# Final gather of an MoE output: the lower-placed expert row of each token taken early, the last item's rows stored in two halves

**Profile.** One profiled execution on the slowest core, in us unless ns is written; L12 is line 12 of the kernel. 1 busy time (PEld: TensorE's weight loads), 2 busy tenths in 40 slices (PEclk: granted clock), 3 DMA queues, 4 the chain that ended last, 5 costly groups with the idle time before them and its releaser, 6 DMA issues.

```text
span 1749.1 us, 22277 instructions
## 1 busy us (share of the span) xinstructions
PE 1605.9 (92%) x8280; PEld 1357.1 (78%) x8280; DVE 1187.4 (68%) x965; ACT 962.0 (55%) x717; POOL 63.4 (4%) x106
## 2 busy tenths in 40 slices
PE   4799899999996997799999999999999999999992
PEld 2486789999995777688788788788787887887881
DVE  1445454444445464588788789788788887887885
ACT  1333243333324333477677677677677676776773
POOL 3002000000000010000000000000000000000001
PEclk9798999999998988899999999999999999999996
DMA  7688374444432825499999999999999999999993
GB/s 226 216 300 300 128 289 145 144 144 149 155 127 98 300 97 192 159 351 375 357 363 377 342 379 370 353 362 364 359 372 369 356 370 360 355 370 357 374 365 103
DMA packets 245798, 492.96 MB, mean 282 GB/s; under 512 B 9839, under 2 KB 11031, under 8 KB 245750
## 3 DMA queue, kind: packets, MB, share of 16 engines
q1 hardware_dynamic: 236912, 471.10, 74.7%
q0 software_dynamic: 6160, 19.42, 3.3%
q10 hardware_dynamic: 2694, 1.99, 0.4%
HBM read 482.46 MB, written 10.25 MB: 282 GB/s over the span
## 4 chain that ended last, share of the span: by engine, by line
PE 90%; DVE 5%; issue 2%; ACT 1%; POOL 1%; DMA 1%; DVEq 0%; POOLq 0%; ACTq 0%
PE ps L1380 19%; PE ps L1382 18%; PE ps L1381 18%; PE ps L1616 4%; PE ps L1617 4%; PE ps L1618 4%; PE ps L1413 2%; PE ps L1627 2%; PE ps L1628 2%; PE ps L1626 2%; PE ps L1442 2%; PE ps L1753 1%; PE ps L1510 1%; PE ps L1592 1%; PE ps L1511 1%
## 5 line engine op out<-in xcount | busy, mean ns | idle before, releaser
L918 DVE TENSOR_TENSOR w_lo<-raw,w_hi 128x2048 fp32r<-128x2048 f32 x368 | 839.5, 2290 | 199.0 <-ACT w_hi L606 197.9
L606 ACT ACTIVATE w_hi<-raw 128x2048 fp32r<-128x2048 f32 x368 | 704.7, 1917 | 294.5 <-PE ps L1382 205.3
L1380 PE MATMUL ps<-w_hi,split 128*128 128x512 f32 x1392 | 557.3, 400 | 27.2 <-DVE w_lo L918 24.7
L1382 PE MATMUL ps<-w_hi,split 128*128 128x512 f32 x1392 | 549.4, 395 | 0.0
L1381 PE MATMUL ps<-w_lo,split 128*128 128x512 f32 x1392 | 549.0, 394 | 0.0
L1380 PEld LDWEIGHTS ps<-w_hi,split 128*128 128x128 f32 x1392 | 265.9, 191 | 90.7 <-DVE w_lo L918 30.2
L1382 PEld LDWEIGHTS ps<-w_hi,split 128*128 128x128 f32 x1392 | 265.2, 191 | 56.8
L1381 PEld LDWEIGHTS ps<-w_lo,split 128*128 128x128 f32 x1392 | 266.3, 191 | 53.6
L1616 PE MATMUL ps<-split,w_hi 128*128 128x320 f32 x448 | 139.3, 311 | 1.1 <-DVE mod L958 1.1
L1617 PE MATMUL ps<-split,w_hi 128*128 128x320 f32 x448 | 139.2, 311 | 0.0
L1618 PE MATMUL ps<-split,w_lo 128*128 128x320 f32 x448 | 139.1, 310 | 0.0
(11 more groups left out here) (259 smaller groups left out, 1382.2 us busy)
## 6 DMA issues: line engine op xcount, KB each, us to landing
raw<-in_moe_w SPq DMA_DIRECT2D x338, 1024.0 KB, 7.0
raw<-in_ada_w SPq DMA_DIRECT2D x48, 1024.0 KB, 6.8
raw<-in_ffn_w SPq DMA_DIRECT2D x42, 1024.0 KB, 5.0
raw<-in_w_in SPq DMA_DIRECT2D x12, 1024.0 KB, 8.9
raw<-in_w_out SPq DMA_DIRECT2D x8, 1024.0 KB, 6.7
item_rows<-plain POOLq DMA_DIRECT2D x12, 512.0 KB, 7.2
plain<-in_x_prompt ACTq DMA_DIRECT2D x2, 512.0 KB, 8.7
tok_rows<-plain POOLq DMA_DIRECT2D x2, 512.0 KB, 3.3
```

What stands on the lines that cost most here:

```text
L606: a.activation(w_hi[:, (s0 + j) % SPL], raw[:, (u0 + j) % RAW], ACT.Copy).then_inc(hi_ready, 1)
L918: v.tensor_tensor(w_lo[:, (s0 + j) % SPL], raw[:, (u0 + j) % RAW], w_hi[:, (s0 + j) % SPL].bitcast(F32), ALU.subtract).then_inc(lo_ready, 1)
L1380: t_.matmul(out, a_hi, b_hi, start=first_, stop=False)
L1382: return t_.matmul(out, a_lo, b_hi, start=False, stop=last_)
```

**Old kernel.**

| what | value |
|---|---|
| time, median of 3 (lowest to highest) | 1746.86 us (1746.7 to 1751.02) |
| profiled execution: its own time, its span | 1750.76 us, 1749.1 us |
| busy share of the span: PE, DVE, ACT, POOL | 92%, 68%, 55%, 4% |
| last matmul ends, copy L870 (1.02 us) starts | 1714.90 us after the span's start |
| stretch 1616 to 1716 us (last item): PE, DVE, ACT busy; DMA share; GB/s | 98.78, 89.27, 75.00 us; 0.89; 330 |
| stretch 1716 to 1749 us: PE, DVE, ACT busy; GB/s | 0.00, 15.56, 8.98 us; 135 |
| VectorE for one block: L1350, L1353, L1355 (sum), L1361, L1363 (norm) | 1.28, 1.22, 1.22, 0.15, 1.28 us |
| ScalarE for one block: L885 with its read, L887 (norm) | 1.06 + 0.19, 0.29 us |
| subtraction L918 (128x2048), least and most of all | 2.28, 2.295 us |

**Computes.**

```python
def moe_swiglu(h, router_w, w1, w3, w2):
    t = h.reshape(B * L, D)
    logits = (t @ router_w).astype(jnp.float32)
    top_v, top_i = lax.top_k(logits, TOP_K)
    gates = jax.nn.softmax(top_v, axis=-1)
    out = jnp.zeros((B * L, D), jnp.float32)
    for e in range(N_EXPERTS):
        w_e = jnp.sum(jnp.where(top_i == e, gates, 0.0), axis=-1)
        out = out + w_e[:, None] * swiglu(t, w1[e], w3[e], w2[e]).astype(jnp.float32)
    return out.astype(h.dtype).reshape(B, L, D)
...
        x = x + gt2 * f
...
    y_prompt = rmsnorm(xp, final_g)
    y_sample = rmsnorm(xs, final_g)
```

**Change tried.** VectorE sorts each token's two places (`place`: lower, higher) and the two gate weights with them (`y_gate`). The GpSimd loop over the items ends one item sooner. During the last item GpSimd fetches the rows of the lower places, multiplies them by weight and adaLN gate and adds the residual. The last item's result is copied in two halves (as that of every item is now), and SyncE stores it in two halves; then only the rows of the higher places are gathered. VectorE needs two passes for a block's sum where it had three, and ScalarE's pass `y_first` is gone. One more block of `item_rows` is filled with zeros in the first layer. The diff, without the names of the new tiles:

```diff
@@ -345,8 +346,11 @@
     y_cp = sem("y_cp")
     y_out = sem("y_out")
     y_free = sem("y_free")
+    y_half = sem("y_half")
+    y_last = sem("y_last")
+    y_early = [sem(f"y_early{b}") for b in range(NBLK)]
+    y_base = sem("y_base")
     y_in = [sem(f"y_in{b}") for b in range(NBLK)]
-    y_gate = sem("y_gate")
     y_sum = sem("y_sum")
     y_std = sem("y_std")
     y_done = sem("y_done")
@@ -459,6 +463,10 @@
             slot = (U_MOE + j) % RAW
             sp.dma_start(raw[:, slot], wblock(d['moe_w1'][0, 0], j, 0)).then_inc(raw_in[slot], 16)
 
+        last_rows = d['item_rows'][bass.ts(n_items - 1, P), :]
+        for c, copied in enumerate((y_half, y_cp)):
+            sp.wait_ge(copied, n_items + c)
+            sp.dma_start(last_rows[:, c * B:(c + 1) * B], e_y[:, c * B:(c + 1) * B]).then_inc(y_last, 16)
         for b in range(NBLK):
             n = BLK[b]
             sp.wait_ge(y_done, b + 1)
@@ -546,7 +554,7 @@
                 gp.wait_ge(f_silu, 1)
                 gp.wait_ge(v_stored, 32 * (l + 1))
                 step(g.memset(zero_rows, 0.0))
-                for e in range(E, NI):
+                for e in range(E - 1, NI):
                     gp.dma_start(d['item_rows'][e * P:(e + 1) * P, :], zero_rows).then_inc(zero_out, 16)
 
         for b in range(NBLK):
@@ -568,7 +576,7 @@
         fetch()
         gp.wait_ge(routed, 1)
         n_items = gp.value_load(table[0:1, EXTRA_MAX:EXTRA_MAX + 1], min_val=E, max_val=NI)
-        with gp.Fori(0, n_items) as i:
+        with gp.Fori(0, n_items - 1) as i:
             gp.wait_ge(xs_tr, i + 2)
             g.tensor_copy(idx_now[:], idx[:, bass.ds(i + 2, 1)]).then_inc(idx_cp, 1)
             gp.wait_ge(idx_cp, i + 1)
@@ -578,13 +586,26 @@
             gp.dma_start(d['item_rows'][bass.ts(i, P), :], e_y).then_inc(y_out, 16)
             gp.wait_ge(y_out, i * 16 + 16)
             g.nop().then_inc(y_free, 1)
+
+        def fetch_outputs(b, j, y, arrived):
+            n = BLK[b]
+            gp.indirect_dma_start(y[b][0:n], None, d['item_rows'],
+                                  bass.IndirectOffsetOnAxis(ap=posi[0:n, j, b:b + 1], axis=0)).then_inc(arrived[b], 16)
+
         gp.wait_ge(pos_int, 1)
         for b in range(NBLK):
+            fetch_outputs(b, 0, y0, y_early)
+        gp.wait_ge(gt2_cp, 2)
+        gp.wait_ge(xtok_cp, NBLK)
+        for b in range(NBLK):
             n = BLK[b]
-            for j, y in enumerate((y0, y1)):
-                gp.indirect_dma_start(y[b][0:n], None, d['item_rows'],
-                                      bass.IndirectOffsetOnAxis(ap=posi[0:n, j, b:b + 1], axis=0)).then_inc(y_in[b], 16)
-
+            gp.wait_ge(y_early[b], 16)
+            step(g.tensor_scalar(y0[b][0:n], y0[b][0:n], y_gate[0:n, 0, b:b + 1], None, ALU.mult))
+            step(g.tensor_tensor(y0[b][0:n], y0[b][0:n], (gt2p if b < 2 else gt2s)[0:n], ALU.mult))
+            g.tensor_tensor(y0[b][0:n], y0[b][0:n], x_tok[0:n, b, :], ALU.add).then_inc(y_base, 1)
+        gp.wait_ge(y_last, 32)
+        for b in range(NBLK):
+            fetch_outputs(b, 1, y1, y_in)
 
     @block.scalar
     def _(act):
@@ -676,7 +697,7 @@
             act.wait_ge(split_used, s + 2)
             if l:
                 act.wait_ge(h_ready, 12 * l)
-                act.wait_ge(zero_out, 16 * EXTRA_MAX)
+                act.wait_ge(zero_out, 16 * (EXTRA_MAX + 1))
             a.activation(uT[:], ps[:, 0:H, 0:T], ACT.Gelu_apprx_tanh).then_inc(u_out, 1)
             ada(*f[1])
             hi_to(s + 4)
@@ -865,18 +886,14 @@
             e_up(N_FFN - 1)
             e_up(N_FFN)
             e_up(N_FFN + 1)
+            act.wait_ge(split_used, i * N_FFN + (S_MOE + N_FFN - 1))
+            act.wait_ge(y_free, i + 1)
+            a.activation(e_y[:, 0:B], ps[:, 3, :], ACT.Copy).then_inc(y_half, 1)
             act.wait_ge(split_used, i * N_FFN + (S_MOE + N_FFN))
-            act.wait_ge(y_free, i + 1)
-            a.activation(e_y[:], ps[:, 3:5, :].rearrange("p a c -> p (a c)"), ACT.Copy).then_inc(y_cp, 1)
+            a.activation(e_y[:, B:D], ps[:, 4, :], ACT.Copy).then_inc(y_cp, 1)
 
 
         a.activation(v_std[:, 0:1], eps[:], ACT.Sqrt)
-
-        def y_first(b):
-
-            n = BLK[b]
-            act.wait_ge(y_in[b], 32)
-            a.activation(y0[b][0:n], y0[b][0:n], ACT.Copy, scale=gate[0:n, 0, b:b + 1]).then_inc(y_gate, 1)
 
         def y_norm(b):
 
@@ -887,12 +904,8 @@
             a.activation(y_sd[0:n, b:b + 1], y_ss[0:n, b:b + 1], ACT.Sqrt, scale=1.0 / D,
                          bias=eps[0:n]).then_inc(y_std, 1)
 
-        y_first(0)
-        y_first(1)
-        y_norm(0)
-        y_first(2)
-        y_norm(1)
-        y_norm(2)
+        for b in range(NBLK):
+            y_norm(b)
 
 
     @block.vector
@@ -1280,7 +1293,6 @@
         ins.then_inc(slot_ready, 1)
         ve.wait_ge(idx_mm, 1)
         v.tensor_copy(idx[:], ps[:, 0, 0:NI + 2]).then_inc(idx_ready, 1)
-        v.tensor_copy(posi[:], pos[:]).then_inc(pos_int, 1)
         ve.wait_ge(exp_done, 1)
         step(v.tensor_scalar(dsum[:], etop[:], 1.0, None, ALU.add))
         step(v.reciprocal(gate[:, 0], dsum[:]))
@@ -1296,6 +1308,17 @@
             step(v.tensor_reduce(tab[:, j:j + 1], inj[:], AX.X, ALU.add))
         step(v.tensor_scalar(tab[:, EXTRA_MAX:], ext2[:, E - 1:E], float(E), None, ALU.add))
         v.tensor_copy(table[:], tab[:]).then_inc(routed, 1)
+
+        v.tensor_tensor(later[:], pos[:, 0], pos[:, 1], ALU.is_gt)
+        v.tensor_tensor(place[:, 0], pos[:, 0], pos[:, 1], ALU.min)
+        step(v.tensor_tensor(place[:, 1], pos[:, 0], pos[:, 1], ALU.max))
+        v.tensor_copy(posi[:], place[:])
+        step(v.tensor_scalar(sooner[:], later[:], -1.0, 1.0, ALU.mult, ALU.add))
+        for j in range(2):
+            v.tensor_tensor(part[:, j, 0], gate[:, j], sooner[:], ALU.mult)
+            ins = v.tensor_tensor(part[:, j, 1], gate[:, 1 - j], later[:], ALU.mult)
+        step(ins)
+        v.tensor_tensor(y_gate[:], part[:, :, 0], part[:, :, 1], ALU.add).then_inc(pos_int, 1)
 
         def xs_split_lo(n):
             ve.wait_ge(xs_tr, n)
@@ -1346,13 +1369,11 @@
         def y_total(b):
 
             n = BLK[b]
-            ve.wait_ge(y_gate, b + 1)
-            step(v.scalar_tensor_tensor(out=y1[b][0:n], in0=y1[b][0:n], scalar=gate[0:n, 1, b:b + 1],
-                                        in1=y0[b][0:n], op0=ALU.mult, op1=ALU.add))
-            ve.wait_ge(gt2_cp, 2)
-            step(v.tensor_tensor(y1[b][0:n], y1[b][0:n], (gt2p if b < 2 else gt2s)[0:n], ALU.mult))
-            ve.wait_ge(xtok_cp, NBLK)
-            v.tensor_tensor(y1[b][0:n], y1[b][0:n], x_tok[0:n, b, :], ALU.add).then_inc(y_sum, 1)
+            ve.wait_ge(y_in[b], 16)
+            step(v.scalar_tensor_tensor(out=y1[b][0:n], in0=y1[b][0:n], scalar=y_gate[0:n, 1, b:b + 1],
+                                        in1=(gt2p if b < 2 else gt2s)[0:n], op0=ALU.mult, op1=ALU.mult))
+            ve.wait_ge(y_base, b + 1)
+            v.tensor_tensor(y1[b][0:n], y1[b][0:n], y0[b][0:n], ALU.add).then_inc(y_sum, 1)
 
         def y_scale(b):
 
```

More of the change, by code:

```diff
@@ L229, in write_program @@
       thr, tokid, at_least, item_id, item_no, slot_no,
-      idx_f, posi_f, dsum, y_ss, y_sd, y_rs)) = views(
+      idx_f, posi_f, dsum, y_ss, y_sd, y_rs, later, sooner, place, part, y_gate)) = views(
         "plain", F32,
@@ L238, in write_program @@
          (NI + 3,), (2, NBLK), (2 * NBLK, NI + 3), (2 * NBLK, NI + 2), (2 * NBLK,), (2 * NBLK,),
-         (NI + 2,), (2, NBLK), (NBLK,), (NBLK,), (NBLK,), (NBLK,)])
+         (NI + 2,), (2, NBLK), (NBLK,), (NBLK,), (NBLK,), (NBLK,),
+         (NBLK,), (NBLK,), (2, NBLK), (2, 2, NBLK), (2, NBLK)])
     idx, posi = idx_f.bitcast(U32), posi_f.bitcast(U32)
```

**Predicted.** TensorE was taken to bound the kernel up to 1714.90 us, with a 34 us serial tail behind; savings of 2.3 + 1.2 + 3.7 + 1.5 = 8.7 us, additions hidden, gave 1738.3 us, range 1734.5 to 1743.5.

**After the run.** The edit hardly moved the run time (-0.19%).

The changed kernel took 1746.91 us (median of 20 runs), the kernel before 1751.49 us over as many; the ratio of their means (1747.29 to 1750.59 us) is 0.9981, with a 95% interval of 0.9972 to 0.999. It is faster by 0.19%, some 3 us, where about 8.6 us were forecast. The kernel before itself stood at 1746.86 us in the three runs known ahead and at 1751.49 us over twenty, so the ratio and stretches inside one trace are what is compared here.

What follows compares the result with a forecast made beforehand.

Steps and rivals of the forecast that it cites:

- the tail behind the last matmul: Serial tail of 34 us with TensorE idle: forecast to shorten by 2.3 + 1.2 + 3.7 + 1.5 = 8.7 us.
- all added work would be hidden: Sorting (about 1.5 us) and GpSimd's nine passes (some 32 us of the last item's 120) should cost no time.
- no drag on the weight splits: Last item: GpSimd's passes should not slow VectorE's weight-split subtractions; a VectorE pass beside GpSimd took 1.28 us for 1080 columns.
- 32 us for the nine: Last item: GpSimd's nine passes at about 3.6 us each, from 2.45 us for 704 columns.
- The strongest way to the other side: Last item: GpSimd doubles a dozen 2.29 us subtractions, TensorE waits some 22 us, time 1760 us; chance of slower 0.05.
- block 0's arrival: Tail: block 0's needed gather, issued at about 1719.4 instead of 1721.74, lands near 1724.9, 2.3 us sooner.
- the 5.5 us of a gather among six: Tail: block 0's second row, gathered from 1721.74, was there at 1727.21; now issued about 1719.4, landing near 1724.9.
- one pass of ScalarE, three of VectorE and shorter waits: Tail after block 0's arrival: ScalarE's pass and handover 1.2 us, VectorE passes 3.7 us, waits about 1 to 2 us saved.
- The sorting: Ten small operations, about 1.5 us, should fit into VectorE's 2.77 us wait ahead of L1303.

**Why the prediction was wrong.**

The prediction held that the tail behind the last matmul would shorten by 8.7 us and that all added work would be hidden. The first came true by more than forecast (10.7 us), the second failed. A third thing, a gain of 2.3 us ahead of the last item, was not in it.

- **The main cause.** During the last item GpSimd's nine passes of 1024 columns over the early rows (weight, gate, residual) run beside VectorE's subtractions of the weight split, lengthen them from 2.29 to up to 4.49 us, and so delay TensorE by 7.8 us. From the seventh item's store to the last copy the kernel takes 129.76 us, where it took 121.95. With the passes alone left out this stretch is 121.99 us and the kernel 0.9929 of the kernel before (with them 0.9981); with the passes kept and the early gathers left out it is 128.48 us; with the passes doubled it is 138.34 us, and the kernel is slower than before (1.0022).
- **The step that failed** was "no drag on the weight splits", a term put at nothing on the reading of one row. The prediction took from a VectorE pass of 1080 columns, which needed 1.28 us while GpSimd worked, that the two don't hinder each other. That pass had begun first, at 609.17 us against 609.23. It was the wrong one to look at: the next VectorE pass, of 804 columns, took 2.03 us, longer than the 1080 columns. By form, the kernel before, 609 to 616 us (busy us, mean ns of one):

```profile
L1063 DVE TENSOR_TENSOR plain<-plain 128x804 f32<-128x804 f32 x1 | 2.0, 2034 | 0.0
L1063 DVE TENSOR_TENSOR plain<-plain 128x528 f32<-128x528 f32 x1 | 1.4, 1376 | 0.0
L1063 DVE TENSOR_TENSOR plain<-pp 128x1080 f32<-128x1080 f32 x1 | 1.3, 1284 | 0.9 <-ACT hf L699 0.9
```

At 1.19 ns per column (1284/1080) the 804 columns need 0.96 us; the other 1.07 us are about what GpSimd's first pass still had to run (to 611.68 us) when this one began (610.49). The 528 columns (0.63 us by the same measure) took 1.38. GpSimd's 2.45 us for its first pass, from which the prediction made 32 us for the nine, lay for 1.22 us beside the VectorE pass that had begun first, so they can't be taken for its own pace; the nine took 38.0 us. That VectorE can be held up stood in the trace of before.
- **The mechanism**, as the timeline of the changed kernel shows it, is that VectorE and GpSimd's passes with two tensors take turns. Such a pass runs from 1629.40 to 1631.98; the subtraction started at 1629.65 takes 4.48 us, which is the rest of that pass (2.33 us) and 2.15 us. GpSimd's next pass, started at 1632.07, takes 4.33 us, about what is left of the subtraction (to 1634.13) and 2.27 us. The next subtraction, started at 1634.06, again takes 4.48. The Trainium skill, in "SBUF — State Buffer", section "Who interferes with whom", says that a VectorE instruction with two SBUF inputs contends with a GpSimd instruction that reads SBUF, not with one that only writes it. The runs agree: 36 memsets, 36.3 us of GpSimd's time that only writes, left every subtraction at 2.295 us or less and the stretch at 122.02 us.
- **Which passes cost.** The same section of the Trainium skill says that whichever starts first keeps the shared ports while the other blocks. The two-tensor passes agree: each of the six holds up the one subtraction that begins within it, which then takes 3.04 to 4.49 us; in all that is some 11 us more than 2.29 us each. The three passes with one tensor and a scalar don't: of the four subtractions that begin within them two took 2.60 and 2.52 us, and two (2.29 and 2.28 us) weren't held up at all, though the GpSimd pass had begun first. So by these rows nearly the whole price lies on the six two-tensor passes, about 1.3 us of TensorE's time each. No run left out only one kind, so this share is read from rows and not shown by a variant.
- **Why it reached TensorE.** A unit of the last item takes TensorE about 2.72 us and VectorE 2.29 us for the split alone, with 0.35 to 0.43 us idle between two. A subtraction of 4.48 us overruns that, and the three buffers of split weights don't cover a row of them: TensorE waited five times for 0.92 to 1.39 us, 5.8 us in all. The remaining 2.0 us of the 7.8 us stand in its busy time, 120.72 us for the stretch where it was 118.75; the first matmul behind each wait is recorded as longer (0.50 us against 0.39), but what makes up the 2.0 us was not taken apart.
- **The strongest way to the other side** that the prediction named, a dozen subtractions doubled by GpSimd's passes and TensorE held up by 22 us, was what happened, at about a third of that size (7.8 us). Four subtractions took over 4 us and four more 2.52 to 3.89 us, which lengthened VectorE's busy time by 11.1 us (103.28 to 114.40), and 3.3 us of that came out of its idle time. The waits are shared: GpSimd too stood still, at up to 7.00 us for a one-tensor pass of the kind that took 2.85 us at best (with the early gathers left out).
- **The tail**, from the last copy's start to the end, shrank by 10.7 us (34.2 to 23.5), forecast 8.7. From the start of the copy to block 0's arrival it was 12.3 us and is 7.7: 4.6 us less, forecast 2.3. The gather is issued 3.3 us after the start of the copy (5.6 before) and block 0 is there 4.3 us later, where the prediction kept the 5.5 us of a gather among six. That the tail gained more than forecast comes from this and was not foreseen. From there to the end it was 21.9 us and is 15.8: 6.1 us less, against 6.4 for one pass of ScalarE, three of VectorE and shorter waits.
- **The term left out** is what the copy in two halves does in the items ahead of the last. The prediction counted it at the end only; from the first to the seventh store it saves 2.3 us (743.75 to 741.41 us), and the four variants of the changed kernel have the same 741.4 to 741.5 us.
- **The sorting** of places and gates on VectorE was hidden, as said: it took 1.2 us, and the pass behind it still waited 1.77 us for ScalarE, as this row of the kernel after shows.

```profile
725.59 1.23 DVE L1326 TENSOR_TENSOR split<-ps,split 128x1024 fp32r<-128x1024 f32 x1 [1.77 <-ACT split L846]
```

- **The number given.** The forecast of 1738.3 us was 8.6 us under 1746.86 us, the median of three runs of the kernel before (its sum of 8.7 us would give 1738.2); against 1751.49 us, its median over twenty, the same step would give 1742.9 us. So about half of the distance to the measured 1746.91 us is the base, and that is the chance of which three runs were taken. The other half, some 4 us, is about what is left of the drag of 7.8 us when 2.0 us more in the tail and 2.3 us from the half copies are taken off.

**What to carry to other kernels.**

An idle GpSimd is not a free one: before work that reads SBUF is moved to it beside VectorE passes with two SBUF inputs, put a price on each pass (here 0.9 us of the bottleneck's time on the mean of nine, 1.3 us if the six two-tensor passes bear it alone) and compare it with what it frees (here 10.7 us in the tail for 7.8 us in the stage before). When a trace holds two engines side by side, look at the instruction that began second, not the one that began first, and compare its time per column with the same operation alone. Work in a serial tail is worth its full length, so moving it out pays most where the passes beside it in its new stage are not lengthened by it; that the engine which takes it in is idle is not enough.

**What the runs showed of the hardware that had not been expected.**

- A 128x2048 subtraction with both inputs in SBUF takes 2.28 to 2.295 us alone and up to 4.49 us beside reading GpSimd passes; beside memsets of GpSimd it stays at 2.295 us or less.
- GpSimd's two-input pass over 1024 columns took 2.58 us where it had begun first and 4.33 us where a subtraction was under way for its first 2 us, with 64 partitions as with 128 (4.33 us in both).
- GpSimd's one-tensor pass with a scalar took 4.08 to 7.00 us, and 2.85 us once with the early gathers left out. Two subtractions that ran within the pass of 7.00 us weren't held up much (2.28 and 2.52 us). Why it gives way where the two-tensor passes don't is left open; no run took it apart.
